# Order of the first loads, early parameters, a moved weight split, the rotary product in its bank, and the last splits by hand

## Chip, cores and metric

One core of a Trainium2 chip runs the kernel. Times are device microseconds of one launch; the median of three runs is the time before. The profiled execution is one more launch, with a trace; its span runs from the first to the last instruction.

## What is computed

One hybrid decoder layer on x of 256 tokens by 1024 channels, float32. Cut to what matters:

```python
u = rms_norm(h, norm_gain)                       # over the 1024 channels
p = u @ w_in                                     # 1024 x 4224
q, k = rotary(p[q]), rotary(p[k])                # x1*cos - x2*sin, x2*cos + x1*sin per head of 64
y_a = causal_attention(q, k, v) * silu(p[ga])    # 8 heads, one block of 256
# RWKV-7 on shifted columns: p + (prev - p) * shift_mu
w_log = -softplus(-(decay_bias + tanh(w_down) @ decay_up)) - 0.5
a = sigmoid(iclr_bias + a_down @ iclr_up)
y_b = group_norm(rwkv7(r, exp(-exp(w_log)), k, v, kk, a)) * gn_gain + gn_bias + bonus
y_b = y_b * silu(p[gb])
h = h + concat([y_a, y_b]) @ w_out
out = rms_norm(h, final_gain)
```

## The kernel before

All 1024 x 4224 weights of the input projection and the 1024 x 1024 of the output projection come in 41 pieces of 512 KB (`PIECES`): piece 0 is wd (the two down-projections, 128 columns), 1 to 4 are k, 5 to 8 r, 9 to 12 v, 13 to 16 ga, 17 to 20 aq, 21 to 24 ak, 25 to 28 av, 29 to 32 gb, 33 to 40 wo. A product in float32 is made of three products of halves: a piece is loaded into one of four buffers w_raw, rounded to w_hi (mostly by ScalarE, `split_hi`, L547; pieces 1 and 2 by GpSimd as a cast, L520), and the rest is subtracted out into w_lo (mostly by GpSimd, `split_lo`, L515; pieces 0, 1, 4, 19, 20, 22 and 39 by VectorE, L748). The inputs u and y are split in the same way (u_hi, u_lo; y_hi, y_lo). w_hi and w_lo have five buffers, so ScalarE's split of piece n waits until TensorE is through with piece n - 5; the load of piece n waits until piece n - 4 is split.

The order of work on all engines is the list `ORDER`. Each engine goes through it and does its own part of every item (`act_part`, `dve_part`, the loops of TensorE, GpSimd and SP); an item that begins with "on" is for the named engines only. At an item ("w", block, q) TensorE multiplies that piece, ScalarE rounds the piece four further on (`LEAD`), GpSimd splits it, and SP loads it. Engines wait for each other by semaphores; VectorE, ScalarE, GpSimd and SP each run strictly in their own order.

The start: SP loads the two halves of x, then wd and three pieces of k; ScalarE's queue loads the identity (64 KB) and the parameters (24.5 KB). TensorE runs eight warm-up products, transposes the normalised x (L1204), runs two more warm-up products behind the transposes (L1416), then wd against u (L1143, L1156, L1159), with k's first products early (L1151), then the rest of k. VectorE scales x (L761), splits piece 0, makes the eight u_lo (L832), splits piece 1, and then does the take of wd: `parameters()` (six operations of L767 and omu of L768, 4 to 13 columns each), the token shift of wd (L843), r_k (L847). ScalarE takes its part of wd into pad_w (L602), waits for VectorE, and takes tanh (L604); its split of piece 4 stands ahead of that, its split of piece 5 behind it and ahead of the tanhs of the up-projection (L620). The up-projection of TensorE (L1218) stands behind k's first piece. Out of the tanhs come the decay, the scans, the gains and the squares of k (L644), which TensorE's norm product (L1229) reads behind r's second piece.

Rotary: `rotate` on VectorE, once per token half of q and of k (n = 0 to 3). Its bank is the projection's PSUM; o = rot or rot_k and tmp are in SBUF.

The end: wo's even and odd pieces are the two column halves. Pieces 33 to 36 (attention's part) run for both token tiles; 37 to 40 wait for y_lo of the RWKV part (L1065) and run for token tile 0, and last, as ("w1", ...), for tile 1. The group norm of a tile runs as mid and var on TensorE, and then in VectorE's `gn` twice per tile: reciprocal (L1057), product (L1060), sum (L1063), wait for ScalarE's rounding to y_hi (L710), y_lo (L1065). VectorE's order there is gn of tile 0 twice, yz of tile 1 (L1051), split 39, gn of tile 1 twice. SP holds only loads and stores there, and GpSimd only the splits.

Of the kernel before, what the change touches and what calls it, by code (L numbers as in the profile page):

```python
# [26 lines left out]
D_MODEL, SEQ, HEAD, HEADS = 1024, 256, 64, 8  # L27
WIDTH = HEAD * HEADS
P = 128
# [20 lines left out]
for _name, _n in (("mu_r", PAIRS), ("mu_k", PAIRS), ("mu_v", PAIRS), ("mu_w", 1), ("decay_bias", PAIRS),  # L50
# [11 lines left out]
POOL_HI = (1, 2)  # L62
WARM_UP, WARM_AGAIN = 8, 2

# [71 lines left out]
def piece_number(item):  # L136
    return PIECES.index(item[1:])
# [31 lines left out]
def hybrid_layer(nc, x, w_blocks, up, const, param, final_gain, a_scratch, t_scratch, out):  # L169
# [6 lines left out]
    with ctx:  # L176
# [3 lines left out]
        def sem(name):  # L180
            return ctx.enter_context(nc.semaphore(name))
# [86 lines left out]
        def pm_all(name):  # L268
            a, b = PARAM[name]
            return prm[:, a:b]  # L270
# [68 lines left out]
        gb_done = sem("gb_done")  # L339
        rot_done = sem("rot_done")  # L340
        nmax = sem("nmax")
# [29 lines left out]
        def taken(eng, *job):  # L371

            b, turn = PLACE[job]
            eng.wait_ge(emptied[b], turn + 1)
# [6 lines left out]
        def empty(ins, job):  # L381

            ins.then_inc(emptied[PLACE[job][0]], 1)
# [53 lines left out]
        def _(sp):  # L437
# [14 lines left out]

            for n in range(RAW_SLOTS):
                load(n)
# [84 lines left out]
        def _(act):  # L539
            A = nc.scalar.activation  # L540

            def split_hi(n):

                act.wait_ge(s_raw[n % RAW_SLOTS], 16 * (n // RAW_SLOTS + 1))
                if n >= SLOTS:
                    piece_used(act, n - SLOTS)
                A(w_hi[n % SLOTS][:, :, :], w_raw[n % RAW_SLOTS][:, :, :], ACT.Copy).then_inc(hi_done, 1)  # L547
# [15 lines left out]

            nc.scalar.dma_start(cst[:, 0:P], const[:, 0:P]).then_inc(s_ident, 16)
            nc.scalar.dma_start(prm[:, :], param).then_inc(s_ident, 16)
            act.wait_ge(eps_done, 1)
# [15 lines left out]
            def act_part(item):  # L582
# [13 lines left out]
                elif kind == "w":  # L596
                    if piece_number(item) + LEAD < len(PIECES):
                        split_hi(piece_number(item) + LEAD)
                elif item == ("take", "wd"):
                    act.wait_ge(zeroed, 6)  # L600
                    bank = full_bank(act, ("wd", 0))
                    A(pad_w[:, 1:SEQ + 1], bank[:, 0:SEQ], ACT.Copy, scale=pm("mu_w")).then_inc(pw_done, 1)  # L602
                    taken(act, "wd", 0)
                    A(wd[0:64, :], wd[0:64, :], ACT.Tanh).then_inc(wd_tanh, 1)  # L604
                elif kind == "take" and a[0] in ("k", "r", "v"):
                    pad = pad_b if a[0] == "r" else pad_a
# [126 lines left out]
        def _(dve):  # L733
# [29 lines left out]

            def parameters():
                for i, (name, s, o) in enumerate((("decay_bias", 0.5, 0.0), ("iclr_bias", 0.5, 0.0), ("k_a", 0.5, 0.0),
                                                  ("k_a", -0.5, 1.0), ("gn_gain", 0.5, 0.0), ("k_k", 0.5, 0.0))):
                    V.tensor_scalar(drv[:, i, :], pm_all(name), s, o, ALU.mult, ALU.add).then_inc(drv_done, 1)  # L767
                V.tensor_scalar(omu[:, :], prm[:, 0:3 * PAIRS + 1], -1.0, 1.0, ALU.mult, ALU.add).then_inc(omu_done, 1)  # L768

# [17 lines left out]
            def rotate(kind, t, dst, n):  # L787

                bank = full_bank(dve, (kind, t))
                v = bank[:, :].rearrange("p (h d) -> p h d", d=HEAD)  # L790
                cos = cn("cos")[:, t * HEAD:(t + 1) * HEAD].unsqueeze(1).to_broadcast([P, HEADS, HEAD])
                sin = cn("sin")[:, t * HEAD:(t + 1) * HEAD].unsqueeze(1).to_broadcast([P, HEADS, HEAD])
                o = dst[:, t, :].rearrange("p (h d) -> p h d", d=HEAD)
                tmp = rtmp[:, (n % 2) * WIDTH:(n % 2 + 1) * WIDTH].rearrange("p (h d) -> p h d", d=HEAD)
                H2 = HEAD // 2
                if n >= 2:
                    dve.wait_ge(rot_done, n - 1)
                V.tensor_tensor(o, v, cos, ALU.mult)
                V.tensor_tensor(tmp[:, :, 0:H2], v[:, :, H2:HEAD], sin[:, :, 0:H2], ALU.mult)
                empty(V.tensor_tensor(tmp[:, :, H2:HEAD], v[:, :, 0:H2], sin[:, :, H2:HEAD], ALU.mult), (kind, t))  # L800
                taken(dve, kind, t)
                V.tensor_tensor(o, o, tmp, ALU.add).then_inc(rot_done, 1)

# [20 lines left out]
            def dve_part(item):  # L824
# [12 lines left out]
                elif item == ("take", "wd"):  # L837
                    parameters()
                    dve.wait_ge(pw_done, 1)
# [121 lines left out]
                elif kind == "S":  # L961

                    dve.wait_ge(rot_done, 2 * TT)
                    for h in (2 * a[0], 2 * a[0] + 1):
# [131 lines left out]
        def _(pe):  # L1096
# [313 lines left out]
            for item in order_of("pe"):  # L1410
# [18 lines left out]
                elif kind in ("qT", "kT"):  # L1429
                    pe.wait_ge(rot_done, 2 if kind == "qT" else 4)  # L1430
                    transposed(kind, *args, rot if kind == "qT" else rot_k)
# [109 lines left out]
```

## Time and profile before

| What | us |
|---|---|
| median of three runs | 198.7 (197.64 to 198.78) |
| profiled execution, own time | 198.86 |
| its span | 196.8 |
| TensorE busy | 182.3 (93%) |
| VectorE, ScalarE, GpSimd busy | 124.9, 97.5, 90.1 |
| chain that ended last | TensorE 71%, VectorE 11%, ScalarE 4% |

The mean granted clock of TensorE is 0.99. Busy TensorE is not TensorE at its peak; what tells where time can be won is where TensorE waits, and for whom. Rows give start and duration in us, so start plus duration is the end; a bracket tells how long the engine stood idle before, and who released it.

### The profile page before, as it was taken

How to read it: one execution, taken by the hardware profiler on the slowest of the kernel's cores; microseconds unless marked ns; L12 is line 12 of the kernel's file. 1: busy time of each engine (PE TensorE's matmuls, PEld its weight loads, DVE VectorE, ACT ScalarE, POOL GpSimd, SP SyncE). 2: the span in 40 equal slices, each digit the busy share in tenths (PEclk: the TensorE clock that was granted, in tenths of full speed). 3: DMA queues.
4: the chain of work that ended last, by engine and by line, in shares of the span. 5: the costliest groups of instructions: out<-in, count | busy, mean ns of one | idle time of the engine just before them, and what ended most of it. 6: DMA issues, size and time to landing. Idle time of an engine off the chain costs nothing.

```text
span 196.8 us, 4370 instructions
## 1 busy us (share of the span) xinstructions
PE 182.3 (93%) x1748; PEld 158.2 (80%) x1748; DVE 124.9 (63%) x272; ACT 97.5 (50%) x183; POOL 90.1 (46%) x52
## 2 busy tenths in 40 slices
PE   7597999999999999999999999999999989999680
PEld 6497899999999987888988877887897867777450
DVE  0599668837727998690265168448247793888862
ACT  3695799734338530346052456554452755630253
POOL 3096439999769540279445226240422413405000
PEclk9999999999999999999999999999999999999879
DMA  5979833655597427886603331512033031600022
GB/s 166 410 237 311 302 130 113 200 185 179 104 228 257 158 61 186 200 292 184 228 31 110 107 107 17 202 16 99 0 107 110 0 110 54 267 0 3 2 107 107
DMA packets 14596, 27.97 MB, mean 142 GB/s; under 512 B 7536, under 2 KB 7664, under 8 KB 14576
## 3 DMA queue, kind: packets, MB, share of 16 engines
q1 hardware_dynamic: 14288, 27.60, 44.4%
q8 instruction: 14, 0.23, 0.5%
q10 hardware_dynamic: 288, 0.09, 0.2%
q14 instruction: 6, 0.05, 0.1%
HBM read 25.85 MB, written 1.84 MB: 141 GB/s over the span
## 4 chain that ended last, share of the span: by engine, by line
PE 71%; DVE 11%; ACT 4%; issue 3%; DVEq 0%; ACTq 0%
PE bank L1104 16%; PE bank L1105 15%; PE bank L1106 15%; PE bank L1333 5%; DVE gn_r L1057 4%; PE bank L1291 2%; DVE yc L1060 2%; DVE tmp_a L983 2%; PE bank L1310 1%; PE bank L1361 1%; PE bank L1250 1%; PE bank L1260 1%; PE bank L1269 1%; PE bank L1218 1%; PE bank L1345 1%
## 5 line engine op out<-in xcount | busy, mean ns | idle before, releaser
L515 POOL TENSOR_TENSOR w_lo<-w_raw,w_hi 128x1024 fp32r<-128x1024 f32 x34 | 82.6, 2441 | 82.0 <-ACT w_hi L547 81.9
L547 ACT ACTIVATE w_hi<-w_raw 128x1024 fp32r<-128x1024 f32 x39 | 40.8, 1058 | 24.8 <-DMA w_raw<-in_ak 11.4
L1104 PE MATMUL bank<-u_hi,w_hi 128*128 128x256 f32 x144 | 41.5, 289 | 0.0
L1106 PE MATMUL bank<-u_lo,w_hi 128*128 128x256 f32 x144 | 40.7, 283 | 0.0
L1105 PE MATMUL bank<-u_hi,w_lo 128*128 128x256 f32 x144 | 40.7, 283 | 0.0
L1104 PEld LDWEIGHTS bank<-u_hi,w_hi 128*128 128x128 f32 x144 | 27.6, 191 | 0.3
L1105 PEld LDWEIGHTS bank<-u_hi,w_lo 128*128 128x128 f32 x144 | 27.6, 192 | 0.0
L1106 PEld LDWEIGHTS bank<-u_lo,w_hi 128*128 128x128 f32 x144 | 27.6, 191 | 0.0
L1104 PE MATMUL bank<-w_hi,u_hi 128*128 128x512 f32 x48 | 19.6, 409 | 0.0
L1106 PE MATMUL bank<-w_lo,u_hi 128*128 128x512 f32 x48 | 18.8, 391 | 0.0
L1105 PE MATMUL bank<-w_hi,u_lo 128*128 128x512 f32 x48 | 18.8, 391 | 0.0
L1104 PE MATMUL bank<-w_hi,y_hi 128*128 128x512 f32 x32 | 15.1, 471 | 1.8 <-DVE y_lo L1065 1.8
L1105 PE MATMUL bank<-w_hi,y_lo 128*128 128x512 f32 x32 | 13.3, 417 | 0.0
L1106 PE MATMUL bank<-w_lo,y_hi 128*128 128x512 f32 x32 | 13.2, 413 | 0.0
L668 ACT ACTIVATE tmp_a<-tmp_a,amax 128x128 f32<-128x128 f32 (+1 forms) x16 | 7.1, 444 | 7.7 <-DVE amax L975 7.7
L748 DVE TENSOR_TENSOR w_lo<-w_raw,w_hi 128x1024 fp32r<-128x1024 f32 x7 | 10.8, 1542 | 0.2 <-ACT w_hi L547 0.2
L1104 PEld LDWEIGHTS bank<-w_hi,u_hi 128*128 128x128 f32 x48 | 9.0, 188 | 2.0
L1106 PEld LDWEIGHTS bank<-w_lo,u_hi 128*128 128x128 f32 x48 | 9.0, 188 | 2.0
L1104 PEld LDWEIGHTS bank<-w_hi,y_hi 128*128 128x128 f32 x32 | 6.4, 199 | 5.0 <-DVE y_lo L1065 2.6
L1105 PEld LDWEIGHTS bank<-w_hi,u_lo 128*128 128x128 f32 x48 | 9.0, 188 | 1.6
L983 DVE TENSOR_SCALAR tmp_a<-tmp_a,amax 128x128 f32<-128x128 f32 (+1 forms) x16 | 8.9, 597 | 0.3
L1057 DVE RECIPROCAL gn_r<-gn_r 128x256 f32<-128x256 f32 x4 | 7.0, 1746 | 2.2 <-ACT gn_r L705 2.2
(200 smaller groups left out, 331.9 us busy)
## 6 DMA issues: line engine op xcount, KB each, us to landing
w_raw<-in_wo SPq DMA_DIRECT2D x8, 512.0 KB, 3.5
w_raw<-in_k SPq DMA_DIRECT2D x4, 512.0 KB, 7.8
w_raw<-in_r SPq DMA_DIRECT2D x4, 512.0 KB, 5.1
w_raw<-in_v SPq DMA_DIRECT2D x4, 512.0 KB, 4.4
w_raw<-in_ga SPq DMA_DIRECT2D x4, 512.0 KB, 4.9
w_raw<-in_aq SPq DMA_DIRECT2D x4, 512.0 KB, 7.0
w_raw<-in_ak SPq DMA_DIRECT2D x4, 512.0 KB, 5.0
w_raw<-in_av SPq DMA_DIRECT2D x4, 512.0 KB, 5.0
```

What stands on the lines that cost most here:

```text
L515: nc.gpsimd.tensor_tensor(w_lo[n % SLOTS][:, :, :], w_raw[n % RAW_SLOTS][:, :, :], w_hi[n % SLOTS][:, :, :].bitcast(f32), ALU.subtract).th ...
L547: A(w_hi[n % SLOTS][:, :, :], w_raw[n % RAW_SLOTS][:, :, :], ACT.Copy).then_inc(hi_done, 1)
L668: A(pr[:, h % 2, lo:hi], pr[:, h % 2, lo:hi], ACT.Exp, scale=HEAD ** -0.5, bias=amax[:, h, 1, t:t + 1], accum_out=amax[:, h, 2, t:t + 1]). ...
L748: V.tensor_tensor(w_lo[n % SLOTS][:, :, :], w_raw[n % RAW_SLOTS][:, :, :], w_hi[n % SLOTS][:, :, :].bitcast(f32), ALU.subtract).then_inc(l ...
L983: V.tensor_scalar(pr[:, h % 2, lo:hi], pr[:, h % 2, lo:hi], amax[:, h, 0, t:t + 1], None, ALU.mult).then_inc(pr_done, 1)
L1057: V.reciprocal(g, g).then_inc(ginv, 1)
L1060: V.tensor_tensor(y, yz[:, pairs, :], g, ALU.mult).then_inc(gn_step, 1)
L1104: mm(out, a_hi, b_hi, start=first, stop=False, skip_group_check=True)
L1105: mm(out, a_lo, b_hi, start=False, stop=False, skip_group_check=True)
L1106: return mm(out, a_hi, b_lo, start=False, stop=last, skip_group_check=True)
L1291: ins = mm(both[par][:, p * P:(p + 1) * P], bk[rows(par), u, :, :].rearrange("p s c -> p (s c)"), kr[rows(par), u, :, :].rearrange("p s c ...
L1333: ins = mm(bank[rows(par), n * C // 2:(n + 1) * C // 2], lhs[rows(par), u, :], cols(rhs[rows(par), u:u + 1, :]), start=True, stop=True)
```

## The change

1. `WARM_AGAIN` from 2 to 1.
2. The loads of the identity and of the parameters go from ScalarE's queue to SP's, behind x and ahead of wd; the loads of pieces 1 to 3 wait for the first half of x.
3. The parameter operations run behind VectorE's scaling of x, ahead of its split of piece 0, and no longer in the take of wd.
4. ScalarE's split of piece 4 goes behind the tanh of wd. Its splits 38, 39 and 40 get places of their own in `ORDER`; the split of 39 out of w_lo goes from VectorE to GpSimd.
5. `rotate` does the two sine products first, waits for them, multiplies the bank by cos in place, waits, and adds bank and tmp into o; the bank is freed by that addition, and those who waited for rot_done wait for the bank.

```diff
-WARM_UP, WARM_AGAIN = 8, 2
+WARM_UP, WARM_AGAIN = 8, 1
-    ("w", "wo", 0), ("PV", 3), ("Yc", 3), ("var", 0), ("on", "dve", "gn", 0, 0), ("on", "dve", "gn", 0, 1),
-    ("w", "wo", 1), ("mid", 1),
-    ("w", "wo", 2), ("on", "act", "gn", 0, 0), ("on", "act", "gn", 0, 1), ("var", 1),
-    ("w", "wo", 3), ("on", "dve", "lo", 39), ("gn", 1, 0), ("gn", 1, 1),
+    ("w", "wo", 0), ("on", "act", "hi", 38), ("PV", 3), ("Yc", 3), ("var", 0), ("on", "dve", "gn", 0, 0), ("on", "dve", "gn", 0, 1),
+    ("w", "wo", 1), ("mid", 1), ("on", "act", "hi", 39),
+    ("w", "wo", 2), ("on", "act", "gn", 0, 0), ("on", "act", "hi", 40), ("on", "act", "gn", 0, 1), ("var", 1),
+    ("w", "wo", 3), ("gn", 1, 0), ("gn", 1, 1),
...
-            for n in range(RAW_SLOTS):
+            sp.dma_start(cst[:, 0:P], const[:, 0:P]).then_inc(s_ident, 16)
+            sp.dma_start(prm[:, :], param).then_inc(s_ident, 16)
+            load(0)
+            sp.wait_ge(s_x[0], 16)
+            for n in range(1, RAW_SLOTS):
                 load(n)
...
-            nc.scalar.dma_start(cst[:, 0:P], const[:, 0:P]).then_inc(s_ident, 16)
-            nc.scalar.dma_start(prm[:, :], param).then_inc(s_ident, 16)
...
                 elif kind == "w":
-                    if piece_number(item) + LEAD < len(PIECES):
+                    if 0 < piece_number(item) <= PIECES.index(("wo", 0)):
                         split_hi(piece_number(item) + LEAD)
+                elif kind == "hi":
+                    split_hi(*a)
...
                     A(wd[0:64, :], wd[0:64, :], ACT.Tanh).then_inc(wd_tanh, 1)
+                    split_hi(LEAD)
...
-            def parameters():
-                for i, (name, s, o) in enumerate(...):
-                    V.tensor_scalar(drv[:, i, :], pm_all(name), s, o, ALU.mult, ALU.add).then_inc(drv_done, 1)
-                V.tensor_scalar(omu[:, :], ...).then_inc(omu_done, 1)
+            for i, (name, s, o) in enumerate(...):
+                V.tensor_scalar(drv[:, i, :], pm_all(name), s, o, ALU.mult, ALU.add).then_inc(drv_done, 1)
+            V.tensor_scalar(omu[:, :], ...).then_inc(omu_done, 1)
...
                 if n >= 2:
-                    dve.wait_ge(rot_done, n - 1)
-                V.tensor_tensor(o, v, cos, ALU.mult)
+                    taken(dve, "aq", n - TT)
                 V.tensor_tensor(tmp[:, :, 0:H2], v[:, :, H2:HEAD], sin[:, :, 0:H2], ALU.mult)
-                empty(V.tensor_tensor(tmp[:, :, H2:HEAD], v[:, :, 0:H2], sin[:, :, H2:HEAD], ALU.mult), (kind, t))
-                taken(dve, kind, t)
-                V.tensor_tensor(o, o, tmp, ALU.add).then_inc(rot_done, 1)
+                V.tensor_tensor(tmp[:, :, H2:HEAD], v[:, :, 0:H2], sin[:, :, H2:HEAD], ALU.mult).then_inc(rot_sin, 1)
+                dve.wait_ge(rot_sin, n + 1)
+                V.tensor_tensor(v, v, cos, ALU.mult).then_inc(rot_cos, 1)
+                dve.wait_ge(rot_cos, n + 1)
+                empty(V.tensor_tensor(o, v, tmp, ALU.add), (kind, t))
...
                 elif item == ("take", "wd"):
-                    parameters()
```

## Rows read from the trace of the kernel before

**Rows 1.** Timeline 0 to 16 us: start, us, engine, line, operation, out<-in, count
```profile
8.31 1.06 ACT L547 ACTIVATE w_hi<-w_raw 128x1024 fp32r<-128x1024 f32 x1
8.85 0.75 DVE L761 TENSOR_SCALAR bk<-xt,stat 128x1024 f32<-128x1024 f32 x1
9.52 1.22 DVE L748 TENSOR_TENSOR w_lo<-w_raw,w_hi 128x1024 fp32r<-128x1024 f32 x1
9.62 2.02 POOL L520 CAST w_hi<-w_raw 128x1024 fp32r<-128x1024 f32 x1 [7.24 <-DMA w_raw<-in_k]
...
11.15 3.23 DVE L832 SCALAR_TENSOR_TENSOR u_lo<-bank,prm,u_hi 128x256 fp32r<-128x256 f32 x8 [0.41 <-ACT u_hi L589]
...
12.71 2.41 POOL L515 TENSOR_TENSOR w_lo<-w_raw,w_hi 128x1024 fp32r<-128x1024 f32 x1
...
14.29 1.91 DVE L748 TENSOR_TENSOR w_lo<-w_raw,w_hi 128x1024 fp32r<-128x1024 f32 x1
```

**Rows 2.** Timeline 15 to 22 us, and line L767 alone (ns min/median/max)
```profile
15.85 2.62 POOL L515 TENSOR_TENSOR w_lo<-w_raw,w_hi 128x1024 fp32r<-128x1024 f32 x1 [0.73 <-ACT w_hi L547]
...
L767 DVE TENSOR_SCALAR drv<-prm x6: 156/156/2370, 16.1 to 18.7; 128x4 f32<-128x4 f32 x6
...
19.02 0.48 DVE L843 SCALAR_TENSOR_TENSOR wd<-bank,omu,pad_w 128x256 f32<-128x256 f32 x1
19.54 0.42 ACT L604 ACTIVATE wd<-wd 64x256 f32<-64x256 f32 x1 [2.45 <-DVE wd L843]
20.10 2.00 PE L1218 MATMUL bank<-wd,up_sb 64*128 64x256 f32 x16 [1.66 <-ACT wd L604]
```

**Rows 3.** Line L1060 alone, then the timeline 162 to 186 us
```profile
L1060 DVE TENSOR_TENSOR yc<-yz,gn_r x4: 425/640/1871, 169.1 to 183.2; 128x256 f32<-128x256 f32 x4
...
162.61 0.40 PE L1106 MATMUL bank<-w_lo,y_hi 128*128 128x512 f32 x1
...
168.34 2.38 POOL L515 TENSOR_TENSOR w_lo<-w_raw,w_hi 128x1024 fp32r<-128x1024 f32 x1 [4.10 <-ACT w_hi L547]
169.14 1.87 DVE L1060 TENSOR_TENSOR yc<-yz,gn_r 128x256 f32<-128x256 f32 x1
170.14 1.05 ACT L547 ACTIVATE w_hi<-w_raw 128x1024 fp32r<-128x1024 f32 x1
171.50 0.42 ACT L710 ACTIVATE y_hi<-yc 128x256 fp32r<-128x256 f32 x1 [0.32 <-DVE yc L1063]
172.00 0.40 PE L1106 MATMUL bank<-w_lo,y_hi 128*128 128x512 f32 x1
...
176.39 1.21 DVE L748 TENSOR_TENSOR w_lo<-w_raw,w_hi 128x1024 fp32r<-128x1024 f32 x1
177.01 2.85 POOL L515 TENSOR_TENSOR w_lo<-w_raw,w_hi 128x1024 fp32r<-128x1024 f32 x1 [6.29 <-ACT w_hi L547]
179.30 0.85 DVE L1060 TENSOR_TENSOR yc<-yz,gn_r 128x256 f32<-128x256 f32 x1
185.07 0.50 PE L1104 MATMUL bank<-w_hi,y_hi 128*128 128x512 f32 x1 [1.83 <-DVE y_lo L1065]
```

**Rows 4.** Windows: from:to, us, PE, PEld, DVE, ACT, POOL busy, PEclk, DMA, GB/s
```profile
186.00:189.40 3.40, 3.40 (x10) 2.63 (x9) 2.91 (x7) 2.11 (x6) 0.00 (x0) 0.51 0.00 0
```

**Rows 5.** DMA queues 0 to 12 us: packets, MB, share of 16 engines; ScalarE's queue
```profile
q10 hardware_dynamic: 288, 0.09, 3.9%
```

**Rows 6.** Timeline 21 to 36 us
```profile
21.26 1.06 ACT L547 ACTIVATE w_hi<-w_raw 128x1024 fp32r<-128x1024 f32 x1 [1.31 <-DMA w_raw<-in_r]
...
33.53 0.84 ACT L644 ACTIVATE rn<-bank,prm 128x256 f32<-128x256 f32 x2 [0.22 <-DVE bank L777]
...
35.55 0.61 PE L1229 MATMUL bank<-cst,rn 128*128 128x2 f32 x5
```

**Rows 7.** Timeline 85 to 89 us
```profile
85.81 5.17 POOL L515 TENSOR_TENSOR w_lo<-w_raw,w_hi 128x1024 fp32r<-128x1024 f32 x2 [1.03 <-ACT w_hi L547]
86.62 2.13 DVE L802 TENSOR_TENSOR rn<-rn,tmp_a 128x512 f32<-128x512 f32 x1
```

More of the change, by code:

```diff
@@ L339, in hybrid_layer @@
         gb_done = sem("gb_done")
-        rot_done = sem("rot_done")
+        rot_sin = sem("rot_sin")
+        rot_cos = sem("rot_cos")
         nmax = sem("nmax")
@@ L762, in _ @@
             dve.wait_ge(s_ident, 32)
-            def parameters():
-                for i, (name, s, o) in enumerate((("decay_bias", 0.5, 0.0), ("iclr_bias", 0.5, 0.0), ("k_a", 0.5, 0.0),
-                                                  ("k_a", -0.5, 1.0), ("gn_gain", 0.5, 0.0), ("k_k", 0.5, 0.0))):
-                    V.tensor_scalar(drv[:, i, :], pm_all(name), s, o, ALU.mult, ALU.add).then_inc(drv_done, 1)
-                V.tensor_scalar(omu[:, :], prm[:, 0:3 * PAIRS + 1], -1.0, 1.0, ALU.mult, ALU.add).then_inc(omu_done, 1)
+            for i, (name, s, o) in enumerate((("decay_bias", 0.5, 0.0), ("iclr_bias", 0.5, 0.0), ("k_a", 0.5, 0.0),
+                                              ("k_a", -0.5, 1.0), ("gn_gain", 0.5, 0.0), ("k_k", 0.5, 0.0))):
+                V.tensor_scalar(drv[:, i, :], pm_all(name), s, o, ALU.mult, ALU.add).then_inc(drv_done, 1)
+            V.tensor_scalar(omu[:, :], prm[:, 0:3 * PAIRS + 1], -1.0, 1.0, ALU.mult, ALU.add).then_inc(omu_done, 1)
             def shift(pad, kind, j, dst):
@@ L961, in dve_part @@
                 elif kind == "S":
-                    dve.wait_ge(rot_done, 2 * TT)
+                    taken(dve, "ak", TT - 1)
                     for h in (2 * a[0], 2 * a[0] + 1):
@@ L1429, in _ @@
                 elif kind in ("qT", "kT"):
-                    pe.wait_ge(rot_done, 2 if kind == "qT" else 4)
+                    taken(pe, "a" + kind[0], TT - 1)
                     transposed(kind, *args, rot if kind == "qT" else rot_k)
```

## The prediction

> **What bounds the kernel now.** I read the profile's page first: TensorE is busy for 93% of the span, and the chain that ended last runs through it for 71% of the span. So an edit on another engine is worth only what it takes from a place where TensorE stands still, or where it runs slowly. The view of waits and the timeline name these places: the start until the transposes, where everything hangs on the load of x and on what follows it [rows 1]; 1.66 us until the decay up-projection, whose input is the tanh of L604 [rows 2]; and 1.83 us until the last output pieces, which wait for VectorE's y_lo [rows 3]. The last wait has a second price: behind it the granted clock is 0.51, the lower level of 1.2 GHz, from 186.0 to 189.4 us [rows 4], so about 1.7 us more are lost there. What is saved early survives only if nothing behind it was just in time.
>
> Then I asked the timeline what each wait hangs on. The tanh waits for wd (L843), wd waits for omu, and omu is the last of the seven small parameter operations. Of the six of L767, from 16.1 on, most last 0.156 us and one 2.37 [rows 2]: it ended at 18.5, and GpSimd's split of piece 3, begun at 15.85, at 15.85 + 2.62 = 18.47. This holding decides the forecast, so the reader should see it elsewhere: the product of L1060, both operands in SBUF, lasts 1.87 and 0.85 us, at its shortest 0.425, where a GpSimd split is running when it starts, and ends 0.29 us behind that split both times (168.34 + 2.38 = 170.72 against 171.01; 177.01 + 2.85 = 179.86 against 180.15) [rows 3]. It goes the other way too: GpSimd's split took 2.85 us, not 2.38, where VectorE's split of piece 39 ran when it was due [rows 3]. Operations with an operand in PSUM show none of it: the eight u_lo take 0.40 us apiece beside GpSimd's work [rows 1].
>
> The Trainium skill (SBUF — State Buffer, Who interferes with whom) has the rule behind it: VectorE and GpSimd share one port pair, and of a GpSimd operation that reads SBUF and a VectorE one with two SBUF inputs or in a 2-port mode, the one that starts first holds it to its end. The trace agrees (1.87 us for 0.42), and the rule speaks against two placements of this change, the parameters beside GpSimd's casts and the 39th split just ahead of a y_lo; by it, as by the rows, the sum below is 198.8, and without it 194.6.
>
> **The first loads and the warm-up.** The two small loads leave ScalarE's queue (two issues) and become third and fourth on SP's, ahead of wd; k's first three pieces are issued once the first half of x has landed. The small packets take 3.9% of 12 us on every DMA engine, 0.47 us [rows 5], and x no longer shares the engines with them: x lands 0 to 0.47 us earlier, I take 0.4. All the bytes ahead of wd and k stay the same, so wd (8.31) and the first piece of k (9.62) land as before if the queue never runs dry; they are 1.31 us apart [rows 1], so the second piece of k lands near 10.9 (an estimate). ScalarE's two issues end long before x is there: nothing. One warm-up product fewer gives TensorE up to 0.5 us, but the next products wait for GpSimd's casts: 0 to 0.2 us, I take nothing.
>
> **Early parameters.** VectorE now does them behind its second scaling of x, at 9.60 - 0.4 = 9.2 us; in a row they are some 0.07 us apart (an estimate: the last of L767 starts at 18.7, 0.2 us behind the end of the held one, with three others between), so 0.5 to 0.6 us. Queued behind them are the split of piece 0, eight u_lo, the split of piece 1 and wd. The split of piece 0, at 9.52 before, can start at 9.7, just behind the start of GpSimd's cast at 9.62. If the cast wins, the split starts near 10.7 and ends near 11.8 (10.74 before); the u_lo then end near 15.0 instead of 14.38, still inside GpSimd's split of piece 2, which ends at 15.1 to 15.3 and for which the split of piece 1 had to wait before as well [rows 1]. So that one ends near 16.4 instead of 16.20, wd no longer waits for parameters: ScalarE's part of it is there at 19.54 - 2.45 = 17.1, wd takes 0.48, the tanh 0.42 [rows 2], so 18.0, and TensorE goes from k's first products (2.1 us from 16.4) into the up-projection at 18.5 instead of 20.10 [rows 2]: 1.6 us earlier.
>
> **ScalarE's split of piece 4 behind the tanh.** It was done before the tanh could start; its reader, VectorE's split of piece 4, comes only behind the up-projections: nothing. But behind it ScalarE meets the split of piece 5, which waited 1.31 us for its load and started at 21.26 [rows 6]; the tanhs of the up-projection are queued behind that. This load is issued when the split of piece 1 is done, and its queue holds the load of piece 4, up and the constants, issued when the split of piece 0 is done. So the chain behind the tanhs does not come earlier; it moves later by 0.2 us (the split of piece 1) to 1.0 us (the split of piece 0), I take 0.5. It ends in the squares, the second done at 33.53 + 0.84 = 34.37, and TensorE's norm product reaches them at 35.55 [rows 6]: a slack of 1.2 us. Of the 1.6 us, 1.2 - 0.5 = 0.7 survive; bounds 0.2 and 1.0.
>
> **The cosine product in its bank.** The last addition had two SBUF operands; four times 0.7 us, it once took 2.13 us, beside a split [rows 7]. Now it reads PSUM. VectorE gains up to 3 us in all and pays two waits on itself in each of four rotations, some 0.1 us each (the overlap that is lost), 0.8 us. Nobody waits for it: the transposes of q and k come later in TensorE's order, and the banks are freed 0.7 us later for av and gb, two projections on: nothing; without this cover at worst the 0.7 us.
>
> **The last splits.** VectorE loses the split of piece 39, 1.21 us at 176.39; operations in a row overlap by 0.08 (9.52 against 8.85 + 0.75 [rows 1]), so 1.13 of the chain. GpSimd gets it, 2.4 us. ScalarE's split 38 now starts when TensorE has left the first output piece (162.61 + 0.40 = 163.0), and GpSimd's is done near 166.6; so the product at 169.14 is free, 0.42 us, and y is ready at 170.0. But split 39 (170.14 to 171.19 [rows 3]) now stands ahead of the rounding of y (171.50 before), which comes to 171.1, and GpSimd's split 39 starts 0.07 us behind ScalarE's, at 171.26. The y_lo at 171.55 has two SBUF operands and is held to 171.26 + 2.38 + 0.29 = 173.93, against 172.38 (171.50 + 0.42, and 0.43 for itself, 0.03 between): +1.55. ScalarE's split 40 waits for the third output piece (172.00 + 0.40 = 172.4) and ends at 173.5, so GpSimd's split 40 is due as split 39 ends. The rows say that a waiting VectorE operation goes in between: the addition at 86.62 ended at 88.75, while two splits ran back to back from 85.81 and took 5.17 us, not 4.8 [rows 7]. Split 40 then runs from 173.9 to 176.3 and holds the next product: 176.6 instead of 176.05, +0.55. Given back: 1.13 of split 39, and 0.43 at the product of 179.30, now free. Together 1.55 + 0.55 - 1.13 - 0.43 = +0.5; with rounding of starts I take +0.6, bounds 0 and +1.0. The clock falls as before.
>
> **Sum.** The profiled execution took 198.86 us, 196.8 of them its span. 198.86 - 0.7 + 0.6 = 198.76, so 198.8; the median of the runs shown is 198.7.
>
> **Rivals.** *VectorE's chain at the end is not held*, because the y_lo slips in ahead of split 39 or its form is not concerned. Then the first y_lo starts 0.4 us earlier, and with 1.13 and 0.43 the chain ends 1.95 us earlier than 185.02, before TensorE is through at 183.24: the wait of 1.83 goes, 198.86 - 0.7 - 1.83 = 196.3, and with it perhaps the slow clock, 194.6. For it: y_lo itself was never beside a split. Against it: the product of the same operands' kind was, twice.
> *Slower, at the start*: GpSimd's second cast gets in ahead of the split of piece 0. It decides if parameters are still left when the second piece of k lands (10.9). That split then ends at 13.1, the u_lo at 16.2, and GpSimd's split of piece 3 (due near 15.6) goes ahead of VectorE's split of piece 1, which ends at 19.1, 2.9 us late. The load of piece 5 is as late, so the squares come at 37.3, and TensorE loses 37.3 - 35.5 = 1.8 us: 198.86 + 1.8 + 0.6 = 201.3. If x gains only 0.2 us, it is so.
> *Slower, at the end*: split 40 takes the port straight behind split 39, so that y_lo waits to 176.3: 2.4 us more, less 0.55: 200.6. Against it stands the addition of 86.62.
> *The start does nothing*, since the chain behind piece 5 takes all: 199.5, in the likeliest case's own range.
>
> **The numbers.** Likeliest 0.62 (own range 197.6 to 199.9), not held 0.14, slower at the start 0.18, slower at the end 0.06. A measurement of this kernel can tell about 1% from no change, here 2 us. Faster by more: 0.14 and 0.02 from the likeliest's low end, 0.16; slower by more: 0.18 and half of 0.06, 0.21; within 1%: 0.63. The range 196.3 to 201.3 leaves out most of the first rival, the upper half of the second and the ends of the likeliest.
>
> **What would show it.** Right: seven parameter operations near 9.2 to 10.8, the up-projection within 0.1 us of k's first products, the norm product now behind the squares with a small wait, the first y_lo of the end lasting over 2 us, TensorE waiting some 1 us and then 2 us in its last 10 us. Wrong: all y_lo at 0.43; the split of piece 1 ending at 17 or later; a split of piece 5 that starts well before 21.3, which would let more of the 1.6 us through; a granted clock at the end that stays high.

## The result, and the profile after

| What | us |
|---|---|
| kernel before, median of 20 executions | 198.62 (197.48 to 198.91) |
| changed kernel, median of 20 executions | 197.38 (196.01 to 198.25) |
| ratio | 0.9947, interval 0.9926 to 0.9968 |
| changed kernel, profiled execution, own time and span | 196.93, 195.1 |
| TensorE busy in it | 183.1 (94%) |

The change gains 0.5%, some 1.0 us: a small gain that the interval separates from nothing, where the prediction had 198.8 against 198.7, no change. The kernel before takes 197.5 to 197.8 us in 9 of its 20 executions and 198.6 to 198.9 in the other 11, so its median moves by 1.1 us with the mix (see the last section). The profiled executions differ by 196.93 - 198.86 = -1.93 us, their spans by -1.7.

The start, from the timeline of the changed kernel (start, us, engine, line, operation, out<-in, count; the brackets are idle time and its releaser). Lines have moved by about five.

```profile
4.19 1.06 ACT L574 ACTIVATE k<-xt 128x1024 f32<-128x1024 f32 x1 [1.96 <-DMA xt<-in_x]
...
7.52 1.06 ACT L552 ACTIVATE w_hi<-w_raw 128x1024 fp32r<-128x1024 f32 x1 [0.86 <-DMA w_raw<-in_wd]
...
7.91 0.52 DVE L772 TENSOR_SCALAR drv<-prm 128x4 f32<-128x4 f32 x6
...
8.61 1.23 DVE L754 TENSOR_TENSOR w_lo<-w_raw,w_hi 128x1024 fp32r<-128x1024 f32 x1
9.30 2.42 POOL L525 CAST w_hi<-w_raw 128x1024 fp32r<-128x1024 f32 x2 [6.91 <-DMA w_raw<-in_k]
9.75 3.22 DVE L838 SCALAR_TENSOR_TENSOR u_lo<-bank,prm,u_hi 128x256 fp32r<-128x256 f32 x8
...
10.79 1.21 PE L1156 MATMUL bank<-u_hi,w_hi 128*128 128x256 f32 x8 [0.68 <-POOL w_hi L525]
...
12.89 2.41 DVE L754 TENSOR_TENSOR w_lo<-w_raw,w_hi 128x1024 fp32r<-128x1024 f32 x1
...
16.72 0.42 ACT L609 ACTIVATE wd<-wd 64x256 f32<-64x256 f32 x1 [0.55 <-DVE wd L848]
17.45 2.00 PE L1223 MATMUL bank<-wd,up_sb 64*128 64x256 f32 x16
...
20.52 1.06 ACT L552 ACTIVATE w_hi<-w_raw 128x1024 fp32r<-128x1024 f32 x1 [2.43 <-DMA w_raw<-in_r]
...
33.41 1.02 PE L1234 MATMUL bank<-cst,rn 128*128 128x2 f32 x8 [0.34 <-ACT rn L650]
```

Beside [rows 1, 2, 6]: the six parameter operations last 0.52 us together, free of GpSimd; the cast comes at 9.30, not 9.62; the tanh at 16.72, not 19.54; the up-projection has no wait and starts 2.65 us earlier (17.45 for 20.10). At the norm product 2.14 us of that are left (33.41 for 35.55), and it now waits for the squares. So the chain behind the split of piece 5 (20.52) has become the bound. Behind its first product, the profile shows no other wait of TensorE over 0.75 us until the end. One warm-up product fewer has no run of its own; TensorE stands for 0.68 us at 10.79 all the same, waiting for GpSimd's cast, so this part alone does not bring the up-projection forward.

The end of the changed kernel, same view, and below it windows (from:to, us, busy times with counts of PE, PEld, DVE, ACT and POOL, granted clock, DMA share, GB/s).

```profile
162.71 2.12 DVE L997 TENSOR_TENSOR y_lo<-ya,y_hi 128x256 fp32r<-128x256 f32 x1 [0.48 <-ACT y_hi L684]
...
169.03 0.41 ACT L716 ACTIVATE y_hi<-yc 128x256 fp32r<-128x256 f32 x1
169.21 4.93 POOL L520 TENSOR_TENSOR w_lo<-w_raw,w_hi 128x1024 fp32r<-128x1024 f32 x2 [4.67 <-ACT w_hi L552]
169.47 2.41 DVE L1070 TENSOR_TENSOR y_lo<-yc,y_hi 128x256 fp32r<-128x256 f32 x1 [1.50 <-ACT y_hi L716]
171.80 1.74 DVE L1062 RECIPROCAL gn_r<-gn_r 128x256 f32<-128x256 f32 x1
173.58 0.84 DVE L1065 TENSOR_TENSOR yc<-yz,gn_r 128x256 f32<-128x256 f32 x1
...
175.37 0.43 DVE L1070 TENSOR_TENSOR y_lo<-yc,y_hi 128x256 fp32r<-128x256 f32 x1 [0.48 <-ACT y_hi L716]
...
183.42 0.55 PE L1109 MATMUL bank<-w_hi,y_hi 128*128 128x512 f32 x1 [1.83 <-DVE y_lo L1070]
...
184.00:187.00 3.00, 3.00 (x8) 2.32 (x8) 2.51 (x6) 2.08 (x6) 0.00 (x0) 0.50 0.01 3
```

The first y_lo is held for 2.41 us, as long as GpSimd's split 39 runs; the next product for 0.84. The last wait is 1.83 us again [rows 3], at 183.42 instead of 185.07, and behind it the clock is at its lower level of 1.2 GHz again [rows 4]. The account of the span: 2.14 us won up to the norm product, 1.65 of them left at the last wait, so the end costs some 0.4 to 0.5. The start decided the result.

### The profile page after: what moved, and what is told of

Read it like the earlier page. It is cut to its first block, busy times and chain, and to the rows that moved or that the text cites. A ratio compares the mean times of both kernels' runs of the same rounds, so it can differ in the third digit from the quotient of the medians.

```text
span 195.1 us, 4365 instructions
## 1 busy us (share of the span) xinstructions
PE 183.1 (94%) x1746; PEld 158.0 (81%) x1746; DVE 121.6 (62%) x271; ACT 97.7 (50%) x183; POOL 92.7 (48%) x53
## 3 DMA queue, kind: packets, MB, share of 16 engines
HBM read 25.85 MB, written 1.84 MB: 142 GB/s over the span
## 4 chain that ended last, share of the span: by engine, by line
PE 67%; DVE 12%; ACT 9%; DMA 5%; issue 5%; SPq 1%; DVEq 0%; ACTq 0%
PE bank L1109 15%; PE bank L1110 14%; PE bank L1111 14%; PE bank L1338 5%; DMA w_raw<-in_r 3%; DVE gn_r L1062 3%; ACT w_hi L552 3%; DMA w_raw<-in_wd 3%; PE bank L1296 2%; DVE w_lo L754 2%; DVE tmp_a L988 2%; DVE u_lo L838 2%; PE bank L1315 1%; PE bank L1366 1%; PE bank L1255 1%
## 5 line engine op out<-in xcount | busy, mean ns | idle before, releaser
L520 POOL TENSOR_TENSOR w_lo<-w_raw,w_hi 128x1024 fp32r<-128x1024 f32 x35 | 85.8, 2466 | 74.0 <-ACT w_hi L552 73.9
L1111 PE MATMUL bank<-w_lo,u_hi 128*128 128x512 f32 x48 | 18.8, 391 | 0.0
L1110 PE MATMUL bank<-w_hi,u_lo 128*128 128x512 f32 x48 | 18.8, 391 | 0.0
L754 DVE TENSOR_TENSOR w_lo<-w_raw,w_hi 128x1024 fp32r<-128x1024 f32 x6 | 9.5, 1580 | 1.3 <-ACT w_hi L552 1.2
L1110 PEld LDWEIGHTS bank<-w_hi,y_lo 128*128 128x128 f32 x32 | 6.3, 197 | 2.3 <-issue 1.0
```

Of the source, the lines that this page charges most:

```text
L520: nc.gpsimd.tensor_tensor(w_lo[n % SLOTS][:, :, :], w_raw[n % RAW_SLOTS][:, :, :], w_hi[n % SLOTS][:, :, :].bitcast(f32), ALU.subtract).th ...
L754: V.tensor_tensor(w_lo[n % SLOTS][:, :, :], w_raw[n % RAW_SLOTS][:, :, :], w_hi[n % SLOTS][:, :, :].bitcast(f32), ALU.subtract).then_inc(l ...
L1110: mm(out, a_lo, b_hi, start=False, stop=False, skip_group_check=True)
L1111: return mm(out, a_hi, b_lo, start=False, stop=last, skip_group_check=True)
```

## Experiments

Ratios are to the kernel before, run in turns on the same chip. The traces are compared at marks ahead of the end, where TensorE's clock differs between executions (last section).

| Run | what differs | median us | ratio (interval) |
|---|---|---|---|
| b_small | before + small loads on SP's queue | 197.75 | 0.9984 (0.9957 to 1.0012) |
| b_wait | before + k held for x | 200.58 | 1.0104 (1.0066 to 1.0142) |
| b_loads | before + both | 197.58 | 0.9982 (0.9956 to 1.0009) |
| b_par | before + early parameters, split 4 behind the tanh | 196.43 | 0.9924 (0.9894 to 0.9954) |
| b_tail | before + new order at the end | 197.93 | 1.0011 (0.9990 to 1.0033) |
| b_rot | before + new rotation | 197.75 | 0.9997 (0.9974 to 1.0020) |
| a_oldtail | after, end of before | 196.32 | 0.9936 (0.9908 to 0.9963) |
| a_psum | after, group norm in PSUM | 193.94 | 0.9807 (0.9784 to 0.9830) |
| p_par | a_psum, first loads of before | 193.99 | 0.9793 (0.9765 to 0.9821) |
| p_par_s4 | p_par, split 4 ahead of the tanh | 194.46 | 0.9809 (0.9780 to 0.9838) |
| p_r0late | a_psum, load of piece 5 later | 195.10 | 0.9844 (0.9810 to 0.9877) |
| p_nowait | a_psum, k not held | 194.13 | 0.9816 (0.9775 to 0.9856) |

### The first loads, one by one

**b_small**, the small loads alone on SP's queue:

```diff
-            nc.scalar.dma_start(cst[:, 0:P], const[:, 0:P]).then_inc(s_ident, 16)
-            nc.scalar.dma_start(prm[:, :], param).then_inc(s_ident, 16)
...
+            sp.dma_start(cst[:, 0:P], const[:, 0:P]).then_inc(s_ident, 16)
+            sp.dma_start(prm[:, :], param).then_inc(s_ident, 16)
             for n in range(RAW_SLOTS):
                 load(n)
```

> The kernel before, with one edit: the identity and the parameters are loaded from SP's queue behind x and ahead of wd, and no longer from ScalarE's; nothing else. Theory S (the small loads, when they share the DMA engines with x, are what made x late): the second half of x lands near 5.4 us, not 7.0, and the up-projection starts near 18.5, not 20.1, held by the parameter operations that still stand behind the split of piece 1; the squares come 0.7 us earlier as the loads of r do, so 1.2 to 1.9 us less in all: ratio 0.990 to 0.994. Theory W (x was late because three more pieces of k were queued behind it): x lands at 6.5 to 7.0, ratio 0.998 to 1.000.

**b_wait**, the hold alone:

```diff
-            for n in range(RAW_SLOTS):
+            load(0)
+            sp.wait_ge(s_x[0], 16)
+            for n in range(1, RAW_SLOTS):
                 load(n)
```

> The kernel before, with one edit: the loads of the first three pieces of k wait until the first half of x has landed; the small loads stay on ScalarE's queue. Theory S: x lands at 7.0 as before, k's pieces at 9.6 or up to 0.5 us later, ratio 0.998 to 1.003. Theory W: the second half of x lands near 5.4 and the ratio is 0.990 to 0.994.

**b_loads**, both edits:

> The kernel before with both edits of the loads (small loads on SP's queue behind x, k's pieces behind the first half of x) and nothing else. Theory S: as the small loads alone, second half of x near 5.4, ratio 0.990 to 0.994, and no difference over 0.2% to that kernel. Theory W: as the wait alone. A third theory (both are needed): only here does x land at 5.4.

ScalarE's first use of x tells when its first half is there: 5.70 us in the kernel before, 5.56 in b_wait, 4.05 in b_small, 4.14 in b_loads. The small loads alone make x 1.65 us earlier. The hold's 0.14 is inside the scatter of the traces whose first loads are those of the kernel before (5.47 to 5.73). The DMA queues from 1.8 to 4.5 us show how (packets, MB, share of the 16 engines), first of the kernel before:

```profile
DMA packets 271, 0.63 MB, mean 233 GB/s; under 512 B 21, under 2 KB 131, under 8 KB 271
...
q1 hardware_dynamic: 150, 0.57, 72.1%
q10 hardware_dynamic: 121, 0.06, 11.3%
```

and of b_small:

```profile
DMA packets 255, 0.98 MB, mean 363 GB/s; under 512 B 16, under 2 KB 16, under 8 KB 255
...
q1 hardware_dynamic: 255, 0.98, 97.6%
```

In the kernel before, ScalarE's queue (q10) moves 0.06 MB in this stretch and SP's 0.57; without q10 SP's moves 0.98. So the small packets cost x far more than the 11.3% that they take themselves. The Trainium skill (DMA: Bandwidth & Descriptors, Queues, rings and completion order) says that a DMA engine takes turns between the queues with work, packet by packet; the trace agrees: 121 packets of q10 go beside 150 of q1, where b_small has 255 of q1 alone. One thing is not separated: in b_small wd, behind x in the same queue, is issued at 2.58 us instead of 1.63. That k is not the cause is shown by b_wait, where it is issued only at 5.49 and x is still late.

But the time stays, against what b_small and b_loads were expected to bring: in b_small wd's split starts at 8.52, not 8.31, since the small packets now come ahead of wd, and the tanh at 19.71, still behind the six parameter operations, which take 2.72 us beside GpSimd's split. Both theories on b_wait missed. Its k comes late: GpSimd's first cast starts at 11.23 instead of 9.62, and the up-projection at 21.38. Where x is late the hold costs 1.3 us at the norm product (36.84 for 35.55); the ratio says more, 1%, as four of the six executions lie 1.5 us or more above the profiled one (199.03). Where x is early it costs nothing (b_loads).

### Early parameters alone

**b_par**: the parameter operations behind the scaling of x, split 4 behind the tanh, nothing else.

```diff
...
-                    parameters()
...
                     A(wd[0:64, :], wd[0:64, :], ACT.Tanh).then_inc(wd_tanh, 1)
+                    split_hi(LEAD)
...
```

> The kernel before with two edits: the parameter operations run ahead of VectorE's split of piece 0, and ScalarE's split of piece 4 stands behind the tanh; the loads are as before, so x lands at 7.0. My prediction's own step, with x late: the parameters meet GpSimd's first cast (9.62), the split of piece 0 starts at 10.7 or later, and either TensorE's up-projection starts near 18.5 with the squares 0.2 to 1.0 us later (ratio 0.995 to 1.000), or the split of piece 1 falls behind GpSimd's split of piece 3, ends near 19, and the ratio is 1.008 to 1.012. The rival (early parameters alone are worth the wait of 1.66 us): ratio 0.991 to 0.993.

This part alone gives at least the whole gain, 0.9924, as the rival of the expectation had it, with x as late as before (5.73). Its rows (timeline):

```profile
9.58 1.40 DVE L767 TENSOR_SCALAR drv<-prm 128x4 f32<-128x4 f32 x6
9.71 3.36 POOL L520 CAST w_hi<-w_raw 128x1024 fp32r<-128x1024 f32 x2 [7.33 <-DMA w_raw<-in_k]
...
10.89 0.16 DVE L768 TENSOR_SCALAR omu<-prm 128x13 f32<-128x13 f32 x1
10.96 1.21 DVE L749 TENSOR_TENSOR w_lo<-w_raw,w_hi 128x1024 fp32r<-128x1024 f32 x1
...
18.80 2.00 PE L1217 MATMUL bank<-wd,up_sb 64*128 64x256 f32 x16
...
20.94 1.06 ACT L547 ACTIVATE w_hi<-w_raw 128x1024 fp32r<-128x1024 f32 x1 [1.70 <-DMA w_raw<-in_r]
```

The cast holds the parameters for 0.9 us, and the split of piece 0 still gets in ahead of the second cast, which begins at 11.0 and lasts 2.09 us, held in its turn. The up-projection stands at 18.80, 1.30 us earlier. And split 5 starts at 20.94, 0.32 earlier than in [rows 6], although the split of piece 1, which lets its load be issued, ended 0.44 later (16.64 for 16.20).

### The end and the rotation

**b_tail** is the new `ORDER` of wo's first four pieces in the kernel before, **a_oldtail** the changed kernel with the old one:

```diff
...
-    ("w", "wo", 3), ("on", "dve", "lo", 39), ("gn", 1, 0), ("gn", 1, 1),
+    ("w", "wo", 3), ("gn", 1, 0), ("gn", 1, 1),
...
```

> The kernel before with one edit: ScalarE's splits 38, 39 and 40 in their new places and the split of 39 out of w_lo on GpSimd. Theory P (the first y_lo of the end is held by GpSimd's split of 39): that y_lo lasts near 2.4 us, not 0.43, the chain ends 0.3 to 0.6 us later and the ratio is 1.001 to 1.003. Rival (the new places are what the change was worth): 1 to 2 us less, ratio 0.990 to 0.995.

> The changed kernel with ScalarE's splits 38 to 40 and the split of 39 as in the kernel before; first loads, parameters, split of 4 and rotation as changed. Theory P: 0.3 to 0.6 us faster than the changed kernel, near 196.9, ratio to before 0.990 to 0.993. Rival: slower than the changed kernel by 1 us or more, ratio 0.998 to 1.003.

In b_tail the last wait comes at 185.49, 0.42 us later than before, with the y_lo held for 2.41 us in the same way; the interval of the times can't tell the 0.2 us of the medians from nothing. a_oldtail is 0.9936, beside the change's 0.9947: the new end gains nothing.

**b_rot** has the new rotation alone.

> The kernel before with one edit: the rotation's cosine product in its bank, the sine products first. Theory N (nobody waits for the rotations): the additions last 0.7 us beside GpSimd's splits, not up to 2.1, VectorE gains about 2 us of busy time, ratio 0.998 to 1.002. Rival: GpSimd's splits or later work come earlier, ratio below 0.997.

Each rotation's last addition lasts 0.69 us; in the kernel before three of the four were held, for 1.65, 2.13 [rows 7] and 1.75 us. TensorE's product out of tmp_a, its last mark ahead of the output pieces, moves from 158.03 only to 157.95, so nobody waited for it.

**a_psum** tests the holding itself: the changed kernel, with the reciprocal and y of the group norm in two PSUM banks that are free by then, so that none of these operations has two operands in SBUF (`gn_y(j)` is half of a bank).

```diff
...
-                    y, g = yc[:, pairs, tok], gn_r[:, t, pairs, :]
+                    y = gn_y(j)
+                    g = banks[PLACE[("var", 0)][0]][:, j * 256:(j + 1) * 256].rearrange("p (a v) -> p a v", a=2)
...
-                    V.reciprocal(g, g).then_inc(ginv, 1)
...
+                    V.reciprocal(g, gn_r[:, t, pairs, :]).then_inc(ginv, 1)
```

> The changed kernel with the group norm's reciprocal and y in two PSUM banks that are free by then, so that no VectorE operation of that chain has two operands in SBUF; order and splits as in the changed kernel. Theory P: all four y_lo last about 0.45 us, the chain ends some 2 us earlier, TensorE's wait of 1.83 us ahead of its last pieces goes or shrinks below 0.5 us; 1.8 us less than the changed kernel, 3.5 us less if the clock then stays high: ratio to before 0.977 to 0.986. If the holding does not come from operands in SBUF, y_lo lasts 2.4 us again and the ratio is 0.994 to 0.998.

From its timeline, with one y_lo that kept its operands in SBUF (L1001) and the one that was moved (L1076), each beside a GpSimd split:

```profile
160.40 4.73 POOL L524 TENSOR_TENSOR w_lo<-w_raw,w_hi 128x1024 fp32r<-128x1024 f32 x2 [4.14 <-ACT w_hi L556]
163.28 2.13 DVE L1001 TENSOR_TENSOR y_lo<-ya,y_hi 128x256 fp32r<-128x256 f32 x1 [0.48 <-ACT y_hi L688]
169.78 4.77 POOL L524 TENSOR_TENSOR w_lo<-w_raw,w_hi 128x1024 fp32r<-128x1024 f32 x2 [4.66 <-ACT w_hi L556]
170.01 0.42 DVE L1076 TENSOR_TENSOR y_lo<-bank,y_hi 128x256 fp32r<-128x256 f32 x1 [1.45 <-ACT y_hi L720]
...
181.50 0.50 PE L1115 MATMUL bank<-w_hi,y_hi 128*128 128x512 f32 x1
```

2.13 us against 0.42, in one execution, as the theory of the holding had it. TensorE has no wait over 0.3 us left in its last 25 us, its clock stays at 2.4 GHz to its last product, and the kernel is 1.9% faster than before, 2.4 us faster than a_oldtail. Against the trace of the changed kernel the last products start 1.92 us earlier (181.50 for 183.42), and the price of the fallen clock, 1.07 us (last section), is gone too. The Trainium skill (SBUF — State Buffer, Who interferes with whom) has the rule: a VectorE operation with at most one SBUF input, outside the 2-port modes, does not contend with GpSimd; the trace agrees.

### What bounds the front

These four stand on a_psum, whose end has no wait of TensorE left.

**p_par**: the loads of the kernel before (the first diff and the second, undone).

> The changed kernel with its group norm kept in PSUM banks (ratio 0.981 to the kernel before, 193.9 us), but with the first loads as they were before: small loads on ScalarE's queue, k not held. Theory L (what x gains early is taken back by the load of piece 5, so the order of the first loads is worth little): x lands 1.6 us later, the up-projection starts near 18.8 instead of 17.5 to 18.0, the norm product waits for no squares, and the kernel is 0.2 to 0.8 us slower than with the new loads: ratio 0.981 to 0.985. Rival X (the 1.6 us of x carry the front): 1.6 us slower, ratio 0.988 to 0.990.

**p_par_s4**: p_par with split 4 ahead of the tanh.

```diff
-                    if 0 < piece_number(item) <= PIECES.index(("wo", 0)):
+                    if piece_number(item) <= PIECES.index(("wo", 0)):
...
-                    split_hi(LEAD)
```

> The kernel p_par, with ScalarE's split of piece 4 put back ahead of the tanh. Theory W (the split waits for its load): that load is issued when the split of piece 0 is done, near 12.1, and lands 4.4 us behind its issue, near 16.5; split 4 ends near 17.6, the drain of wd, wd and the tanh come behind it, the up-projection starts at 19.4 to 19.7 instead of 18.8: 0.5 to 0.9 us slower than p_par, ratio higher by 0.002 to 0.005. Rival N (as the prediction had it, moving the split is worth nothing): same as p_par to 0.2 us, up-projection at 18.8.

**p_r0late**: the load of piece 5 waits until the constants are there.

```diff
+                    if item == ("w", "k", 0):
+                        sp.wait_ge(s_const, 16)
                     load(piece_number(item) + RAW_SLOTS)
```

> The changed kernel with its group norm kept in PSUM banks, but SyncE issues the load of piece 5 only when the constants have landed, near 17.3 to 17.8, instead of at 15.3 to 15.8: 1.5 to 2.2 us later. Theory R (the load of piece 5 sets the front through ScalarE's split 5 and the squares): split 5 starts 1 to 2 us later, TensorE's norm product stands 12.9 us behind it as in the other traces (33.41 for 20.52, 33.97 for 21.09), its wait grows from 0.4 to 1.3 to 2.4 us, and the kernel is 1 to 2 us slower: ratio 0.986 to 0.991. Rival F (TensorE is held by something else there): no change, 0.979 to 0.983.

**p_nowait**: k's pieces issued at once.

> The changed kernel with its group norm kept in PSUM banks, but k's first three pieces are issued at once, not behind the first half of x. Theory S (x is early because the small loads stand behind it on SyncE's queue, not because k waits): x as early, ScalarE's square at 4.0 to 4.2; wd and k land as before or up to 0.5 us later, the same time to 0.4 us: ratio 0.979 to 0.984. Rival K (k shares the engines with x, and the hold frees it): the square starts 0.5 us or more later, and the kernel is 0.5 to 1 us slower, 0.984 to 0.987.

Three starts from each of twelve traces, in us: the up-projection (U), ScalarE's split of piece 5 (S), and the norm product (N). N is what TensorE alone would give, U + 15.46, or what the chain through S gives, S + 12.88, whichever is later, in all twelve to 0.04 us (the two constants are read from these traces):

| trace | U | S | U + 15.46 | S + 12.88 | N |
|---|---|---|---|---|---|
| before | 20.10 | 21.26 | 35.56 | 34.14 | 35.55 |
| b_small | 20.27 | 21.94 | 35.73 | 34.82 | 35.74 |
| b_wait | 21.38 | 22.70 | 36.84 | 35.58 | 36.84 |
| b_loads | 19.90 | 21.51 | 35.36 | 34.39 | 35.36 |
| b_par | 18.80 | 20.94 | 34.26 | 33.82 | 34.26 |
| p_par | 18.53 | 20.68 | 33.99 | 33.56 | 33.99 |
| p_par_s4 | 19.04 | 21.63 | 34.50 | 34.51 | 34.53 |
| p_nowait | 20.36 | 22.35 | 35.82 | 35.23 | 35.82 |
| after | 17.45 | 20.52 | 32.91 | 33.40 | 33.41 |
| a_oldtail | 17.77 | 20.86 | 33.23 | 33.74 | 33.74 |
| a_psum | 17.97 | 21.09 | 33.43 | 33.97 | 33.97 |
| p_r0late | 17.54 | 21.54 | 33.00 | 34.42 | 34.42 |

p_r0late shows it as a cause: with the load issued at 17.25 instead of a_psum's 15.84, S moves from 21.09 to 21.54 and N by the same 0.45, although U is 0.43 earlier; the ratio is 0.9844 for 0.9807, some 0.7 us (p_r0late scatters from 194.4 to 196.1 us, above all of a_psum's times, and the profiled execution is the lowest of these). The sign is that of theory R; its size, 1 to 2 us, was too large, since split 5 followed its load after 4.29 us here and after 5.25 in a_psum. With early parameters and the loads of the change U is at 17.5 to 18.0 and S decides; with those of before U is at 18.5 to 18.8 and U decides. Both end at much the same N, and p_par and a_psum can't be told apart (0.9793 and 0.9807): the new order of the first loads is worth nothing here. p_par_s4 has N 0.54 us later than p_par and a median 0.47 higher, the low end of what was expected, though the intervals of the two ratios overlap: split 4 waits 0.82 us for its load and stands ahead of wd's drain (17.47 for 16.57), and U is at 19.04 for 18.53. So by the traces its place behind the tanh is worth 0.5 us where the parameters are early and x is late. p_nowait has x early without the hold, as the theory of the small loads had it, and the same median as a_psum; its profiled execution is one of two in six near 195.7, the others take 193.8 to 194.3 (see the last section).

From the issue of its load to its own start, split 5 takes 4.27 to 4.29 us in b_par, p_par and p_r0late, and 5.0 to 5.6 in the other nine. What chooses is not settled: p_par and p_par_s4 issue it at 16.41 and 16.53, behind the same loads, and get 4.27 and 5.10.

## Why the prediction was wrong in direction

**The step that failed** is the one on split 5: that the chain behind the tanhs "does not come earlier; it moves later by 0.2 us (the split of piece 1) to 1.0 us (the split of piece 0), I take 0.5". It moved earlier, by 0.74 us in the changed kernel and by 0.32 in b_par, and for two different reasons. In the changed kernel the load of piece 5 was issued 0.91 us earlier (15.32 for 16.23), as the split of piece 1 ended at 15.30 and not at the 16.4 of the prediction; split 5 followed 5.20 us behind its issue, for 5.03 before. In b_par, whose x is that of the kernel before, the split of piece 1 ended later, as predicted (16.64 for 16.20), but split 5 followed after 4.27 us. In p_par_s4 the load took 5.10 us, and the shift was +0.37, inside the predicted 0.2 to 1.0. The form of the step was right: what survives is the slack plus the shift of S. The slack was 35.56 - 34.14 = 1.4 (1.2 taken), the shift -0.74 (+0.5 taken), which gives 2.1 instead of 0.7, and 2.14 were measured.

**x's gain** was mis-sized: 0 to 0.47, 0.4 taken; alone it is 1.65 (b_small), in the changed kernel 1.51 (4.19 for 5.70). 0.47 us was what the small packets take by themselves [rows 5]; what they took from x's own queue was left out. In the changed kernel the split of piece 0 starts at 8.61 instead of 9.52, and the split of piece 1 is done earlier; how much of the 0.91 us is x's alone stays open, as b_loads, with x as early, ends that split at 16.01. For the front as a whole little hangs on it: with x late it wins 1.29 us (b_par) and 1.56 (p_par), helped by the shorter time from issue to split, and with x early 1.58 to 2.14.

**The early parameters** went as predicted, term by term, where x is late: held by the first cast, the split of piece 0 from 10.7 to 11.9 in p_par (10.7 to 11.8 predicted), the split of piece 1 ending at 16.38 (16.4), the up-projection at 18.53 (18.5). The rival "slower at the start" needed the second cast ahead of the split of piece 0. In b_par, where x gains nothing, which the prediction took to decide for that rival, the split came first all the same.

**ScalarE's split 4 behind the tanh**, costed at nothing: wrong where the parameters are early and x is late, by 0.5 us, as the trace of p_par_s4 shows. Its load is issued when the split of piece 0 is done; the parameters make that 12.0 there (10.7 before), and the split that waits for it would stand ahead of the tanh. In the changed kernel the split of piece 0 ends at 9.8, and no run has split 4 ahead of the tanh there.

**The tail** was right in its mechanism and nearly in its size: y_lo held for 2.41 us (2.38 predicted), the next product for 0.84 (held by 0.42, 0.55 predicted), VectorE in between the two splits, not behind both, +0.42 in b_tail for +0.6. One holding was not foreseen: attention's y_lo at 162.71 lasts 2.12 us, not 0.43. It cost nothing, as VectorE had stood for 2.16 us behind it and now stands for 0.46. The rival "not held" fell, since the form is concerned; a_psum shows what it would have brought. From 0.9947 to 0.9807 are 1.4%, some 2.8 us, where the rival had 2.5 to 4.2 between it and the forecast. **The rotation** was nothing, as costed, though the prediction counted one held addition where there were three. **The clock** fell as before in the profiled execution; the "about 1.7 us" put on it are 1.07 (last section).

The sum: -2.14 + 0.45 = -1.7 us of the span, for -0.7 + 0.6.

## What to carry to other kernels

When two chains meet, write both as "start + fixed length" from one trace, and price an edit by the later of the two; a gain on one is worth only the slack, and the slack moves when the other chain moves. Don't cost a load that shares the engines by its bytes or by its own packets' time alone, and don't assume that a load lands at a fixed time behind its issue: bound it from both sides, as here 4.3 to 5.6 us. Where a short VectorE operation has to run beside GpSimd's, give it an operand in PSUM before moving work around it: that took the ratio from 0.9947 (the changed kernel) to 0.9807, over twice what the whole change gained.

## What the runs showed of the hardware

**Small packets on a second queue** are dear to the first: 88.5 KB on ScalarE's queue made x's first half 1.65 us late, over three times the 0.47 us of the packets themselves.

**The clock at the lower level comes and goes with the same wait.** Behind a last wait of 1.82 to 1.84 us the granted clock fell to 0.50 in the profiled executions of before, after, b_loads, b_rot and a_oldtail and stayed at 1.00 in those of b_small, b_wait, b_par and b_tail. Windows of b_tail and of a_oldtail (TensorE alone):

```profile
186.00:188.00 2.00, 2.00 (x10) 1.00 0.01 4
```

```profile
186.00:188.00 2.00, 2.00 (x7) 0.50 0.03 11
```

10 products against 7 in the same 2 us. What that costs can be read between the first product behind the wait and VectorE's last scaling of the output, here of the kernel before and of b_tail:

```profile
193.18 0.49 DVE L1089 TENSOR_SCALAR kT<-kT,stat 128x512 f32<-128x512 f32 x1
```

```profile
192.53 0.49 DVE L1091 TENSOR_SCALAR kT<-kT,stat 128x512 f32<-128x512 f32 x1
```

From 185.07 and 185.49 that is 8.11 us with the fall and 7.04 without. It is 8.11 or 8.12 in all five traces with the fall and 7.04 or 7.05 in all four without, so the fall costs 1.07 us. The two times of the kernel before are as far apart, 1.1 us, and its profiled execution, with the fall, has the longer one (198.86); that every longer one has a fall is likely, not shown. Without the wait the executions of a_psum, p_par and p_par_s4 lie within 0.9 us each.

**It happens at the start too.** In the profiled execution of p_nowait TensorE stood for 0.85 and 0.87 us near 11 and 12 us, and then:

```profile
12.00:14.00 2.00, 1.80 (x11) 0.74 0.75 188
14.00:16.00 2.00, 2.00 (x11) 0.50 0.90 338
16.00:18.00 2.00, 2.00 (x18) 0.90 0.95 381
```

11 products in 2 us where b_small, which waited for 0.40 and 0.94 us there, has 19 at a clock of 1.00. That is why U is at 20.36 in this trace. The other execution near 195.7 has a mean granted clock of 0.997 against 0.982 in this one, so the clock doesn't seem to be its cause. Why one execution falls and another doesn't stays open.
